# Hybrid attention layer on eight cores: the last own pieces and the sliding attention move from the tail into the middle

## The chip, the cores and the metric

The kernel runs on all 8 cores of one Trainium2 chip. Every core computes 128 of the 1024 token rows and talks to no other core. The metric is the device time in microseconds (us) of the slowest core.

## What is computed

One decoder layer with two attention branches, batch 1, 1024 tokens, width 2048, everything in float32:

```python
h = layer_norm(x) * (1 + scale) + shift            # shift, scale, gate from c @ w_ada + b_ada
fq, fk, fv, flog, sq, sk, sv, g_fox, g_swa, m_fox, m_swa = split(h @ w_in)
o_fox = forgetting_attention(fq, fk, fv, flog, b_f)         # 8 heads of 128, causal, all keys
o_swa = sliding_window_attention(sq, sk, sv, sinks)         # 16 query heads of 64, 4 key heads, window 128
y_fox = (o_fox * silu(g_fox)) @ w_br_fox
y_swa = (o_swa * silu(g_swa)) @ w_br_swa
merged = sigmoid(m_fox) * y_fox + sigmoid(m_swa) * y_swa
z = ALPHA * x + gate * (merged @ w_out)
out = layer_norm(z) * ln_g + ln_b
```

## The kernel before, in words

**Precision.** A float32 product is made of three TensorE matmuls. Each operand is split in a high part (rounded to the matmul's type) and a low part (the rest), and hi*hi, hi*lo and lo*hi are summed (`products`, `unit`). Activations are split once; weights are split as they stream in: ScalarE (ACT) copies the high part (`split_hi`, L613), VectorE (DVE) subtracts to get the low part (`split_lo`, L890), and in the late part of the kernel GpSimd (POOL) does every third low part (L595).

**Pieces.** The weight stream is a list of pieces of 128x512 numbers (256 KB), loaded in pairs by SP's queue (L552) into raw buffers. Kinds of pieces:
- `("K", h, c)` and `("V", h, c)`: a quarter of the key or value projection of head h, for all 1024 tokens. 24 matmuls of 512 columns (`unit_chunk`, L1262). Four chunks make a head's K or V.
- `("own", job, c)`: a projection for the core's own 128 tokens, 3 matmuls of 512 columns (L1251 to L1253). A job is mostly 16 pieces: fq0, fq1 (queries), gf0, gf1 (fox gate), sq0, sq1, sk, sv, gs0, gs1 (sliding attention and its gate), m0 to m7 (merge gates).
- `("gate", cg, r)`: DVE multiplies it by a column of c; TensorE has no part in it.
- `("yf", n, c)`, `("ys", n, c)`, `("out", n, c)`: the branch outputs and the output projection, 32, 32 and 64 pieces.

**Order.** `make_schedule` writes the order of all pieces by hand, with tasks behind some of them; every engine walks the same list `ALL`. There are three stages after the opening:
- the middle: units of heads 1 to 7, each followed by own pieces (4 behind every unit chunk), and gate pieces for heads 3 to 6. Attention of head h-1 (`v_turn`, `scores`, `p_turn`, `p_v`) hangs behind own pieces in head h's K chunks;
- the tail (`TAIL_FILL`): 64 own pieces (m4 to m7) with the attention of head 7 and the whole sliding attention (`s_load`, `s_turn`, four groups of `s_scores`, `s_p_turn`, `s_p_v`) between them;
- the end phase (`END`): 32 yf, 32 ys and 64 out pieces.

**How far ahead.** ACT and DVE split `AHEAD` = 3 positions ahead of the position whose tasks they do, later up to 8 (`REACH`). A task of ACT or DVE at position p therefore stands in their queues behind the split of p+3 and ahead of the split of p+4:

```python
if p < TAIL + AHEAD + 3:
    for q in ahead:
        split_hi(q)
for task, *args in after:
    if task in tasks:
        tasks[task](*args)
```

In the tail and the end phase `LATER` holds some of these tasks back by 1 to 6 positions. It has no effect before `TAIL`.

**Memory.** h (hi and lo, 16 blocks of 1024) fills most of the on-chip memory until the last unit of head 7. Results that must wait (gates, sq, sk, sv) are written to DRAM (`stage`) through a buffer `staging` of two halves and read back later (`fetch`). Each core has 7 raw buffers of a pair once h's second half is dead, and 13 once the last own piece has been used.

**ScalarE's functions.** `scores` and `s_scores` use Exp, the gates' `own_out` uses Sigmoid (L742, L744).

## Time and profile before

| what | us |
|---|---|
| median of 3 runs | 942.95 (940.28 to 943.03) |
| the profiled execution | 944.63 |
| its span on the slowest core (core 4) | 942.9 |
| spans of all cores | 925.4 to 942.9 |
| TensorE busy | 857.3 (91%) |
| VectorE busy | 549.7 (58%) |
| ScalarE busy | 416.9 (44%) |
| GpSimd busy | 95.2 (10%) |
| HBM traffic | 188.88 MB read, 6.29 MB written |

The profile gives busy times as a union over the span of one core. A busy TensorE is one that has a matmul in flight, so a half-rate clock shows as busy too; the granted clock of a stretch (1.00 is 2.4 GHz, 0.50 is 1.2 GHz) has to be read beside it.

### The profile page before, as it was taken

What the parts mean: (1) busy time and instruction counts of PE and PEld (TensorE: products, weight loads), DVE (VectorE), ACT (ScalarE), POOL (GpSimd) and SP (SyncE); (2) the same over time, 40 slices, a digit from 0 to 9 for tenths busy, and PEclk for the clock granted to TensorE, in tenths of its full rate; (3) what the DMA queues carried; (4) which work ended last, traced back from release to release, by engine and by line L of the source; (5) the groups of instructions that cost most, each with busy time, mean ns of one, the idle gap of its engine ahead of it and who ended that gap; (6) DMA issues with size and microseconds to landing.
All of it is one profiled execution on the core that took longest, in us unless ns stands there. A gap on an engine that the chain in (4) does not pass through costs nothing.

```text
span 942.9 us, 14144 instructions; the slowest of 8 cores (925.4 to 942.9 us)
## 1 busy us (share of the span) xinstructions
PE 857.3 (91%) x4332; PEld 661.3 (70%) x4332; DVE 549.7 (58%) x772; ACT 416.9 (44%) x693; POOL 95.2 (10%) x83
## 2 busy tenths in 40 slices
PE   4989999998999999999999999999977789986883
PEld 1566666676888887889888778878855568755662
DVE  3556555385545564554366555534445884786995
ACT  3532222344535443442344345345347774554771
POOL 1000000000000000000000000000012231453560
PEclk9889999998999999999999999999998887899997
DMA  8999964343344566665466665644469663699971
GB/s 237 333 343 335 296 232 161 113 144 112 115 152 145 161 210 210 214 207 170 143 198 194 207 212 192 211 167 144 157 195 321 222 234 123 222 330 310 336 264 45
DMA packets 56200, 196.09 MB, mean 208 GB/s; under 512 B 6064, under 2 KB 6712, under 8 KB 53824
## 3 DMA queue, kind: packets, MB, share of 16 engines
q1 hardware_dynamic: 49216, 181.52, 58.8%
q10 hardware_dynamic: 6912, 13.68, 4.2%
q8 instruction: 37, 0.61, 0.3%
q14 instruction: 35, 0.29, 0.1%
HBM read 188.88 MB, written 6.29 MB: 207 GB/s over the span
## 4 chain that ended last, share of the span: by engine, by line
PE 72%; DMA 12%; DVE 7%; issue 3%; ACT 3%; SPq 1%; ACTq 1%; DVEq 0%; POOL 0%; POOLq 0%
PE units L1262 34%; DMA late_f<-w_main 9%; PE own_bank L1251 6%; PE own_bank L1253 6%; PE own_bank L1252 6%; PE turn_bank L1276 3%; DMA x_raw<-x_turned 2%; DVE w_lo L890 2%; PE own_bank L1262 1%; PE units L1251 1%; PE units L1253 1%; PE units L1252 1%; PE score_banks L1262 1%; PE score_banks L1246 1%; DVE late_r L890 1%
## 5 line engine op out<-in xcount | busy, mean ns | idle before, releaser
L890 DVE TENSOR_TENSOR w_lo<-w_raw,w_hi 128x512 fp32r<-128x512 f32 x281 | 192.9, 710 | 211.9 <-ACT w_hi L613 210.0
L613 ACT CAST w_hi<-w_raw 128x512 fp32r<-128x512 f32 x287 | 171.0, 621 | 214.2 <-PE units L1262 123.6
L1262 PE MATMUL units<-h_hi,w_hi 128*128 128x512 f32 x480 | 155.0, 404 | 1.2 <-DVE h_lo L964 1.2
L1262 PE MATMUL units<-h_lo,w_hi 128*128 128x512 f32 x480 | 151.7, 397 | 0.0
L1262 PE MATMUL units<-h_hi,w_lo 128*128 128x512 f32 x480 | 151.7, 397 | 0.0
L1251 PE MATMUL own_bank<-w_hi,h_hi 128*128 128x512 f32 (+1 forms) x253 | 102.2, 404 | 8.3 <-DVE w_lo L890 7.0
L1262 PEld LDWEIGHTS units<-h_hi,w_lo 128*128 128x128 f32 x480 | 90.7, 189 | 22.2
L1262 PEld LDWEIGHTS units<-h_lo,w_hi 128*128 128x128 f32 x480 | 90.8, 189 | 22.0
L1262 PEld LDWEIGHTS units<-h_hi,w_hi 128*128 128x128 f32 x480 | 87.4, 190 | 21.0 <-issue 3.0
L1253 PE MATMUL own_bank<-w_hi,h_lo 128*128 128x512 f32 (+1 forms) x253 | 98.4, 389 | 0.0
L1252 PE MATMUL own_bank<-w_lo,h_hi 128*128 128x512 f32 (+1 forms) x253 | 98.4, 389 | 0.0
L1251 PEld LDWEIGHTS own_bank<-w_hi,h_hi 128*128 128x128 f32 x253 | 48.6, 192 | 23.0 <-issue 13.9
L1253 PEld LDWEIGHTS own_bank<-w_hi,h_lo 128*128 128x128 f32 x253 | 48.9, 193 | 10.5
L1252 PEld LDWEIGHTS own_bank<-w_lo,h_hi 128*128 128x128 f32 x253 | 49.0, 194 | 9.6 <-issue 1.0
L582 POOL MEMSET late_r<- 128x1024 f32 x1 | 1.0, 962 | 519.5 <-PE units L1262 519.5
L613 ACT CAST late_r<-late_f 128x512 fp32r<-128x512 f32 x72 | 41.9, 619 | 23.6 <-PE own_bank L1253 7.2
L890 DVE TENSOR_TENSOR late_r<-late_f,late_r 128x512 fp32r<-128x512 f32 x44 | 39.7, 924 | 21.4 <-ACT late_r L613 20.7
L1085 DVE SCALAR_TENSOR_TENSOR gate_acc<-w_raw,c_sb,gate_acc 128x512 f32<-128x512 f32 x60 | 44.9, 749 | 11.0 <-DMA w_raw<-w_main 7.8
L890 DVE TENSOR_TENSOR w_lo<-late_f,w_hi 128x512 fp32r<-128x512 f32 x46 | 44.0, 990 | 11.7 <-ACT w_hi L613 11.3
L595 POOL TENSOR_TENSOR late_r<-late_f,late_r 128x512 fp32r<-128x512 f32 x28 | 39.5, 1412 | 67.6 <-ACT late_r L613 67.6
L656 ACT ACTIVATE h_hi<-work,mod 128x1024 fp32r<-128x1024 f32 x16 | 18.4, 1152 | 52.5 <-DVE work L944 52.5
L613 ACT CAST w_hi<-late_f 128x512 fp32r<-128x512 f32 x60 | 35.1, 618 | 13.2 <-DMA late_f<-w_main 8.1
(306 smaller groups left out, 1310.0 us busy)
## 6 DMA issues: line engine op xcount, KB each, us to landing
w_raw<-w_main SPq DMA_DIRECT2D x192, 512.0 KB, 4.6
late_f<-w_main SPq DMA_DIRECT2D x66, 512.0 KB, 13.5
ada_ring<-w_ada_tiles SPq DMA_DIRECT2D x11, 2048.0 KB, 15.4
ada_more<-w_ada_tiles SPq DMA_DIRECT2D x5, 2048.0 KB, 16.8
x_raw<-x_turned SPq DMA_DIRECT2D x8, 1024.0 KB, 16.7
staged<-staging ACTq DMA_DIRECT2D x20, 256.0 KB, 2.3
late_f<-staged ACTq DMA_DIRECT2D x18, 256.0 KB, 12.6
w_raw<-w_start SPq DMA_DIRECT2D x8, 384.0 KB, 18.3
```

The costliest lines, as they stand in the source:

```text
L582: nc.gpsimd.memset(late_r1[:, 0:4, MID].bitcast(F32), 0.0)
L595: nc.gpsimd.tensor_tensor(slot_lo[w_slot(w)], raw, slot_hi[w_slot(w)].bitcast(F32), ALU.subtract).then_inc(S["pool_lo"], 1)
L613: nc.scalar.copy(slot_hi[w_slot(w)], raw).then_inc(S["piece_hi"], 1)
L656: nc.scalar.activation(h_hi[:, k, :], work[:, k % 2, :], ACT.Identity, bias=mod[:, 0, k:k + 1]).then_inc(S["h_hi_ready"], 1)
L890: tt(slot_lo[w_slot(w)], raw, slot_hi[w_slot(w)].bitcast(F32), ALU.subtract).then_inc(S["piece_lo"], 1)
L1085: ins = stt(out=gate_acc[:], in0=raw, scalar=c_sb[:, r:r + 1], in1=gate_acc[:], op0=ALU.mult, op1=ALU.add)
L1246: return nc.tensor.transpose(dst, src, ident[:])
L1251: mm(dst, s_hi, m_hi_, start=start, stop=False, skip_group_check=True)
L1252: mm(dst, s_hi, m_lo_, start=False, stop=False, skip_group_check=True)
L1253: return mm(dst, s_lo, m_hi_, start=False, stop=stop, skip_group_check=True)
L1262: last = mm(banks[a], w, h[:, k, halves[a]], start=(k == 0 and part == 0), stop=(stop and part == 2))
L1276: last = mm(T[g:g + 32, 0:2 * P], c_sb[:, r:r + 1].broadcast_to([P, 32]), ada_tile(k)[:, r, :], start=(r < 4), stop=(r >= KD - 4), skip_gr ...
```

## The change

What it does:
- `OWN_JOBS` has a new order, and all 272 own pieces stand in the middle. Each of 48 unit chunks (K and V of heads 1 to 7 without K of head 1 and V of head 7) is followed by 5 to 8 of them. The four chunks of V of head 7 stand last, with no own pieces behind them.
- The sliding attention's four groups go behind own pieces in the V chunks of heads 3 to 6. Its inputs are read back from DRAM once for each group (four reads of at most 128 KB), and its tiles share memory and PSUM banks with the fox attention (`v_hi`, `v_lo`, `pt_hi`, `pt_lo`, `scratch`, `T`, `SB`).
- gf0 and gf1 stay on the chip (`gfx`).
- The tail is gone. The attention of head 7 goes behind ys pieces, ys comes ahead of yf.
- 14 low parts near the start of the middle are made by POOL. The raw buffers, spare slots and end-phase tiles have new places; 7 raw buffers are there from V of head 7's first chunk and 13 from its second.
- `LATER` holds back fewer tasks.

```diff
-OWN_JOBS = ["fq0", "fq1", "gf0", "gf1", "sq0", "sq1", "sk", "sv", "gs0", "gs1"] + [f"m{n}" for n in range(8)]
+OWN_JOBS = ["fq0", "fq1", "sq0", "sk", "sv", "gs0", "gf0", "gf1", "sq1", "gs1"] + [f"m{n}" for n in range(8)]
-TAIL_FILL = 4 * KD
-    units = [(kind, h, c) for h in range(1, FOX_HEADS) for kind in "KV" for c in range(UNIT_PIECES) if (kind, h) != ("K", 1)]
-    blocks = (len(left) - TAIL_FILL) // KD
+    units = [(kind, h, c) for h in range(1, FOX_HEADS) for kind in "KV" for c in range(UNIT_PIECES)
+             if (kind, h) not in (("K", 1), ("V", FOX_HEADS - 1))]
+    blocks = len(left) // KD
+            if c == 3 and 3 <= head <= 6:
+                late = late + [("s_load", head - 3)]
+        elif 3 <= head <= 6:
+            early = {0: [("s_turn", head - 3)], 1: [("s_scores", head - 3)]}.get(c, [])
+            late = {1: [("s_p_turn", head - 3)], 2: [("s_p_v", head - 3)]}.get(c, [])
...
+    for c, tasks in enumerate(([("og_f",)], [("fox_turn", 0), ("swa_turn", 0)],
+                               [("fox_turn", 1), ("swa_turn", 1), ("end_load", "m")], [("v_out", 7), ("end_load", "last m")])):
+        put(("V", FOX_HEADS - 1, c), *tasks)
...
+LATE_TASKS = {("ys", 0, 4): [("v_turn", 7, 0)], ("ys", 1, 0): [("v_turn", 7, 1)], ("ys", 1, 3): [("scores", 7)],
+              ("ys", 2, 3): [("p_turn", 7)], ("ys", 2, 7): [("p_v", 7)], ("ys", 3, 2): [("end_load", "lng")],
+              ("ys", 3, 4): [("fox_turn", 2)], ("ys", 3, 6): [("end_load", "lnb")], ("yf", 0, 3): [("end_load", "x")]}
...
-TAIL = len(SCHEDULE) - TAIL_FILL
+TAIL = len(SCHEDULE) - 1
...
-POOL_LO = [w for w in range(POOL_FROM, len(W_ITEMS)) if w % 3 == 0]
+POOL_LO = [w for w in range(W_INDEX["V", 1, 0], W_INDEX["K", 2, 1]) if W_ITEMS[w][0] == "own" and w % 5 in (1, 3)]
+POOL_LO += [w for w in range(TAIL_W, len(W_ITEMS)) if w % 3 == 0]
...
-LATER = {"scalar": {"scores": 3, "s_scores": 4},
-         "vector": {"v_turn": 1, "p_turn": 1, "fox_turn": 1, "s_turn": 1, "s_scores": 1, "s_p_turn": 1, "swa_turn": 1, "y_out": 6}}
+LATER = {"scalar": {"scores": 3}, "vector": {"v_turn": 1, "p_turn": 1, "fox_turn": 1, "y_out": 1}}
```

The new `s_load` and `s_turn` of ACT, and what its `s_scores` does (the same four exponentials and the sinks' as before):

```python
def s_load(G):
    ...
    act.dma_start(sq_raw[:], staged_d[STAGE_OF["own_out", f"sq{half}"]][:, cols]).then_inc(L["sq"], 16)
    ...
def s_scores(G):
    act.wait_ge(S["s_max_ready"], G + 1)
    for i in range(4):
        w = s_w[:, i, :]
        nc.scalar.activation(w, w, ACT.Exp, bias=s_neg_max[:, i:i + 1], accum_out=s_sum[:, i:i + 1])
    nc.scalar.activation(s_sink[:], s_sink[:], ACT.Exp).then_inc(S["s_exp_done"], 1)
```

How rows move. **ACT, the exponentials of the sliding attention.** Before, in the tail, for the first of the groups. L613 is the split's high part, L744 and L825 the sigmoid and the exponentials (`late_f` holds the scores):

```order
L613 CAST late_r<-late_f 128x512 [waits raw_loaded_3,piece_used]
L613 CAST w_hi<-late_f 128x512 [waits raw_loaded_3,piece_used]
L825 ACTIVATE late_f,s_sum<-late_f,s_neg_max 128x256 [waits s_max_ready]
L825 ACTIVATE late_f,s_sum<-late_f,s_neg_max 128x256 x3
L828 ACTIVATE s_sink<-s_sink 128x4
L613 CAST w_hi<-late_f 128x512 [waits raw_loaded_4,piece_used] x2
L613 CAST w_hi<-late_f 128x512 [waits raw_loaded_5,piece_used]
```

Now, in V of head 4 (second group), around its chunk 1. L633 is the high part of a split, L769 a sigmoid of a gate, L853 the exponentials (`scratch` holds the scores):

```order
L769 ACTIVATE staging<-own_bank 128x512 [waits piece_used,staged_out_0]
L633 CAST w_hi<-w_raw 128x512 [waits raw_loaded_2,piece_used] x2
L633 CAST w_hi<-w_raw 128x512 [waits raw_loaded_0,piece_used]
L784 DMA staged<-staging 128x512 [waits own_read]
L633 CAST w_hi<-w_raw 128x512 [waits raw_loaded_0,piece_used]
L853 ACTIVATE scratch,s_sum<-scratch,s_neg_max 128x256 [waits s_max_ready]
L853 ACTIVATE scratch,s_sum<-scratch,s_neg_max 128x256 x3
L854 ACTIVATE s_sink<-s_sink 128x4
L633 CAST w_hi<-w_raw 128x512 [waits raw_loaded_1,piece_used] x2
```

The exponentials stood four positions behind their scores in a stretch where splits ran up to 8 ahead; they now stand at the position of the scores, behind the split of the third own piece after it and ahead of the fourth's.

**DVE, the same place in the change.** L914 is the low part of a split, L1153 to L1162 mask and maximum of the sliding scores, L1117 a gate piece, L1166 and L1171 belong to `s_p_turn`:

```order
L914 TENSOR_TENSOR w_lo<-w_raw,w_hi 128x512 [waits piece_hi] x4
L1153 SCALAR_TENSOR_TENSOR scratch<-dist,score_banks 128x256 [waits ss_done]
L1153 SCALAR_TENSOR_TENSOR scratch<-dist,score_banks 128x256 x3
L1160 TENSOR_REDUCE s_neg_max<-scratch 128x4 [waits ss_read]
L1161 TENSOR_TENSOR s_neg_max<-s_neg_max,neg_sinks 128x4 [waits dve_step]
L1162 TENSOR_TENSOR s_sink<-s_neg_max,sinks_sb 128x4 [waits dve_step]
L914 TENSOR_TENSOR w_lo<-w_raw,w_hi 128x512 [waits piece_hi] x2
L1117 SCALAR_TENSOR_TENSOR gate_acc<-w_raw,c_sb,gate_acc 128x512 [waits raw_loaded_2,gate_added] x2
L1166 TENSOR_TENSOR s_inv<-s_sum,s_sink 128x4 [waits s_exp_done]
```

The `x4` ahead of the scores are the group's own pieces 0 to 3, the `x2` behind them its own piece 4 and the next unit chunk.

**ACT, the start of the end phase in the change.** L788 reads the merge gates back, L723 is `v_out` of head 7:

```order
L788 DMA late_f<-staged 128x512 [waits staged_out_1]
L633 CAST late_r<-late_f 128x512 [waits raw_loaded_3,piece_used] x2
L723 COPY scratch<-units 128x1024 [waits piece_used,p_turned]
L788 DMA late_f<-staged 128x512 [waits piece_used,staged_out_0]
L788 DMA late_f<-staged 128x512 [waits staged_out_1]
L788 DMA late_f<-staged 128x512 [waits staged_out_0] x2
L633 CAST late_r<-late_f 128x512 [waits raw_loaded_4,piece_used] x2
```

The copy and four reads stand between the splits of the fourth and the fifth ys piece.

## Rows read from the trace of the kernel before

**Rows 1.** Windows: length, busy PE, PEld, DVE, ACT, POOL, PE clock, DMA share, GB/s.
```profile
265.00:690.50 425.50, 424.15 (x2027) 345.15 (x2026) 222.22 (x337) 176.98 (x292) 0.00 (x0) 1.00 0.56 182
693.30:807.20 113.90, 89.78 (x411) 72.16 (x411) 71.38 (x115) 69.51 (x139) 28.15 (x22) 0.84 0.69 227
807.20:868.90 61.70, 52.12 (x214) 37.95 (x213) 48.22 (x55) 36.31 (x65) 28.68 (x19) 0.97 0.91 294
868.90:928.70 59.80, 48.17 (x197) 36.20 (x195) 51.19 (x54) 37.05 (x64) 32.04 (x21) 0.97 0.74 256
928.70:942.90 14.20, 0.14 (x1) 0.00 (x0) 8.52 (x17) 1.49 (x2) 0.00 (x0) 0.58 0.21 74
820.00:910.00 90.00, 71.40 (x292) 51.77 (x290) 76.61 (x84) 55.55 (x100) 48.32 (x33) 0.98 1.00 330
```

**Rows 2.** PE's waits in the tail: us in total, times, longest.
```profile
PE own_bank L1251 <- ACT staging L744: 13.6, 4, 5.6
```

**Rows 3.** Timeline of PE in the middle: first matmuls of two own pieces in a row.
```profile
568.71 0.40 PE L1251 MATMUL own_bank<-w_hi,h_hi 128*128 128x512 f32 x1
569.41 0.39 PE L1251 MATMUL own_bank<-w_hi,h_hi 128*128 128x512 f32 x1
```

**Rows 4.** Timeline of PE in the tail: p_v, s_p_v, s_p_turn, each with the next piece.
```profile
731.67 0.30 PE L1251 MATMUL turn_bank<-v_hi,pt_hi 128*128 128x128 f32 x1
...
734.37 0.45 PE L1251 MATMUL own_bank<-late_r,h_hi 128*128 128x512 f32 x1
...
762.31 0.19 PE L1251 MATMUL units<-late_r 128*128 128x64 f32 x1
...
764.90 0.48 PE L1251 MATMUL own_bank<-late_r,h_hi 128*128 128x512 f32 x1
...
767.74 1.03 PE L1246 MATMUL units<-ident,late_f 128*128 128x128 f32 x8
768.53 0.48 PE L1251 MATMUL own_bank<-w_hi,h_hi 128*128 128x512 f32 x1
```

**Rows 5.** Timeline in the middle: scores of head 5, then DVE, ACT and the next splits.
```profile
561.12 0.40 PE L1447 MATMUL score_banks<-cum_rows,pick 72*128 72x512 f32 x1
...
563.11 0.62 PE L1262 MATMUL units<-h_hi,w_hi 128*128 128x512 f32 x2
...
563.38 1.23 DVE L1049 TENSOR_REDUCE neg_max<-score_banks 128x1 f32<-128x1024 f32 x1 [0.28 <-PE score_banks L1253]
...
564.68 1.28 ACT L715 ACT_TABLE_LOAD   x1 [4.24 <-DVE neg_max L1049]
...
567.08 1.65 ACT L613 CAST w_hi<-w_raw 128x512 fp32r<-128x512 f32 x3
...
567.79 3.29 DVE L890 TENSOR_TENSOR w_lo<-w_raw,w_hi 128x512 fp32r<-128x512 f32 x5 [3.19 <-ACT w_hi L613]
```

**Rows 6.** Timeline in the tail: the sliding attention's first group on DVE and ACT.
```profile
740.17 1.40 DVE L1126 SCALAR_TENSOR_TENSOR late_f<-late_f,units 128x256 f32<-128x256 f32 x4
...
743.34 0.16 DVE L1135 TENSOR_TENSOR s_sink<-s_neg_max,sinks_sb 128x4 f32<-128x4 f32 x1
...
743.58 1.28 ACT L825 ACT_TABLE_LOAD   x1 [4.59 <-DVE s_sink L1135]
...
746.95 1.64 ACT L613 CAST w_hi<-late_f 128x512 fp32r<-128x512 f32 x3
```

**Rows 7.** Timeline of PE and window 215:220.7 (columns of Rows 1): a wait in the middle.
```profile
215.04 0.76 PE L1251 MATMUL own_bank<-w_hi,h_hi 128*128 128x512 f32 x1 [3.55 <-DVE w_lo L890]
...
215.00:220.70 5.70, 5.66 (x13) 4.46 (x14) 3.64 (x6) 2.26 (x3) 0.00 (x0) 0.50 0.60 184
```

**Rows 8.** Transfers: reads of staged results in the tail, and page part 6 for whole run.
```profile
DMA to landing us min/median/max: 4.9/10.8/19.8
...
w_raw<-w_main SPq DMA_DIRECT2D x192, 512.0 KB, 4.6
...
staged<-staging ACTq DMA_DIRECT2D x20, 256.0 KB, 2.3
```

More of the change, by code:

```diff
@@ L142 @@
 for _p, (_item, _tasks) in reversed(list(enumerate(SCHEDULE))):
-    ALL[_p + STAGE_LATER][1].extend([("stage",) + t for t in _tasks if t[0] in ("own_out", "gate_out") and t[1] not in Q_JOBS])
+    for _t in _tasks:
+        if _t[0] in ("own_out", "gate_out") and _t[1] not in KEPT_JOBS:
+            ALL[_p + (1 if _t[1] == "m7" else STAGE_LATER)][1].insert(0, ("stage",) + _t)
 POSITION = {item: p for p, item in enumerate(ITEMS)}
@@ L440, in build @@
         st_out = [sem(f"staged_out_{i}") for i in range(2)]
-        L = {n: sem("loaded_" + n) for n in ("small", "flw", "valid", "gfx", "sq", "sk", "sv", "gs", "x", "gate",
+        L = {n: sem("loaded_" + n) for n in ("small", "flw", "valid", "sq", "sk", "sv", "gs", "x", "gate",
                                              "gate_bias", "lng", "lnb")}
@@ L540, in _ @@
                         continue
[L542 to L546 removed]
+                    if before is None:
+                        last_v_wait(sp, 0 if slot < RAW_SLOTS + TAIL_SLOTS else 1)
                     elif before < 0:
@@ L596, in _ @@
                                             ).then_inc(S["pool_lo"], 1)
+                for w in POOL_LO:
+                    if w < TAIL_W:
+                        pool_split(w)
+                for G in range(4):
+                    pool.wait_ge(S["pv_done"], G + 3)
+                    nc.gpsimd.memset(kz_hi.bitcast(F32), 0.0)
+                    nc.gpsimd.memset(kz_lo.bitcast(F32), 0.0).then_inc(S["zeroed"], 1)
+                for w in POOL_LO:
+                    if w >= TAIL_W:
+                        pool_split(w)
             @block.scalar
@@ L706, in v_turn @@
                         act.wait_ge(S["pv_done"], h)
+                    if half == 0 and 3 <= h <= 6:
+                        act.wait_ge(S["spv_done"], h - 2)
                     nc.scalar.copy(v_hi[:, 4 * half:4 * half + 4, :], T[:].rearrange("p (j d) -> p j d", j=4)
@@ L1102, in s_turn @@
-                def s_turn(_):
-                    for half in range(2):
-                        dve.wait_ge(S["sq_hi_ready"], half + 1)
-                        tt(sq_lo[:, half], U[:, 2 + half, :].rearrange("p (j t) -> p j t", j=4),
-                           sq_hi[:, half].bitcast(F32), ALU.subtract).then_inc(S["sq_ready"], 1)
-                    dve.wait_ge(S["kz_hi_ready"], 2)
+                    own_read_wait(dve, "gf1")
+                    dve.wait_ge(S["o_read"], FOX_HEADS - 1)
+                    early = o_fox[:, 0:(FOX_HEADS - 1) * P]
@@ new lines, in og_f, with fox_turn, s_turn @@
+                    tt(early, early, gfx[:, 0:(FOX_HEADS - 1) * P], ALU.mult).then_inc(S["og_ready"], 1)
+                def fox_turn(part):
+                    dve.wait_ge(S["og_f_hi_ready"], part + 1)
+                    bank, blocks = fox_parts[part]
+                    tt(og_f_lo[:, blocks, :], bank, og_f_hi[:, blocks, :].bitcast(F32), ALU.subtract).then_inc(S["og_f_ready"], 1)
+                def s_turn(G):
+                    if G == 0:
+                        dve.wait_ge(S["far_ready"], 1)
+                        own(ts(dist[:, 0, :], dist[:, 0, :], prev_far[:], None, ALU.add))
+                    dve.wait_ge(S["kz_hi_ready"], 2 * G + 2)
@@ L1481, in gate_out, with fox_turn @@
                     last.then_inc(S["gate_summed"], 1)
-                def fox_turn(half):
-                    pe.wait_ge(S["og_ready"], 1)
-                    dst = T[:] if half == 0 else SB[:, 0, :]
-                    if half == 1:
+                def fox_turn(part):
+                    if part == 0:
+                        pe.wait_ge(S["og_ready"], 1)
+                    if part == 2:
+                        pe.wait_ge(S["o_read"], FOX_HEADS)
                         pe.wait_ge(S["pt_ready"], 2 * FOX_HEADS)
-                    for j in range(4):
-                        last = turn(dst[:, j * P:(j + 1) * P], o_fox[:, (4 * half + j) * P:(4 * half + j + 1) * P])
+                    bank, blocks = fox_parts[part]
+                    for j in range(blocks.stop - blocks.start):
+                        n = blocks.start + j
+                        last = turn(bank[:, j, :], o_fox[:, n * P:(n + 1) * P])
                     last.then_inc(S["fox_turned"], 1)
```

358 lines of the change are left out of this document (173 added, 185 removed).

## The prediction

> **What bounds the kernel now.** I read the windows by stage first. From 265 to 690.5 PE is busy for 424.2 of 425.5 us at a granted clock of 1.00, while DVE and ACT are busy for about half of it and DMA for 0.56: the middle is PE's alone. The tail (693.3 to 807.2) is not: in 113.9 us PE is busy for 89.8, at a clock of 0.84. The end phase (807.2 to 928.7, 121.5 us) leaves PE idle for 9.6 + 11.6 = 21.2 us, with DMA at 1.00 and 330 GB/s from 820 to 910 and DVE busy for 76.6 of those 90 us. The finish after the last matmul takes 14.2 us [rows 1]. PE's waits say why the tail is slow: 13.6 us in four waits for ACT, which reads the own bank only when its queue gets there [rows 2]. So work taken out of the tail and put into the middle should cost its PE time at full clock and nothing else, if the middle's other engines keep up. That "if" is the whole question, and I read it from the timelines.
>
> **The change, part by part.** I write it against the profiled execution, 944.6 us.
>
> *Removed:* the tail, 113.9 us [rows 1].
>
> *Own pieces in the middle:* 64 more. Two of them start 0.70 us apart there [rows 3], so 64 x 0.70 = 44.8 us, all on the path, since PE is the bound. For its next piece PE needs one ACT copy (a third of 1.65) and one low part on DVE (3.29 / 5 = 0.66 us) [rows 5]: a shade less than 0.70, so longer runs of own pieces can be fed, but nothing is caught up in them.
>
> *Sliding attention in the middle:* per group on PE: six 512-column matmuls for the scores, twice what an own piece takes, 1.4 us; eight transposes 767.74 to 768.53, 0.8; s_p_v 762.31 to 764.90, 2.6 [rows 4]; two transposes 0.2. That is 5.0 us, four times 20.0. Fifteen transposes of both branches' outputs come ahead of the end phase, at 0.1 each 1.5 us.
>
> *The new wait.* The scores of a group stand behind own piece 0 of V's chunk 1. The mask, maximum and exponentials stand in DVE's and ACT's queues ahead of the split of own piece 4, as the order shows. After the scores PE has own pieces 1 to 3, 3 x 0.70 = 2.1 us, and then waits for that split. The chain, from rows: DVE starts 0.27 us after PE's end (563.11 to 563.38, rows 5); from the first mask to the start of the last small operation plus its 0.16 us are 743.50 - 740.17 = 3.3 us; ACT from its table load to the next split 746.95 - 743.58 = 3.4 us, 0.1 us after DVE [rows 6]; split high to split low 0.7 us and the low part 0.66 [rows 5]; I estimate 0.15 us more to PE's start. Together 8.6 us, less 2.1: PE stands still for 6.5 us. The fox attention's scores don't cost this, because a unit chunk of 5.6 us (563.11 to 568.71) stands behind them and its chain (561.12 is their start, 567.79 the first low part) ends inside it [rows 3, 5]. A standstill also costs clock. After 3.55 us without work PE ran from 215.04 to 220.7 at a clock of 0.50 [rows 7]; 5.66 us of work at half rate instead of full is about 2.7 us lost (matmuls 0.23 apart against 0.43). I take that for each: 4 x (6.5 + 2.7) = 36.8 us. Every exponential here follows a sigmoid of a gate (gf0, gs1, m2, m4), so the table load is in all four.
>
> The bounds of one such wait: from below the 2.1 us cover could grow if own piece 4 were split by then, which the order excludes, so below I take the chain without a table load and without the slow spell, 5.2 us, four times 20.8; from above, 9 us of wait and a spell twice as long, 14.4, four times 58.
>
> The Trainium skill bears on this place ("ScalarE: Activation LUTs", section "What ACT_TABLE_LOAD costs"): a switch costs a load of 1283 ns and a drain of 1380 ns. The trace agrees on the load, 1.28 us, but between DVE's maximum and the load it shows no more than 0.1 us [rows 5, 6]. By the page's sum each of the four waits would be 1.4 us longer.
>
> *Small ones:* `s_turn` puts five small splits on DVE and ACT ahead of own piece 4; by the same reckoning about 0.5 us over the cover, four times 2. sk now ends inside a run of own pieces, so PE waits once for ACT's copy, 1 us. Together 3. POOL's 14 early splits I cost at nothing: they shorten waits of DVE around the forget gate (3.55 us at 215.04, rows 7) by less than one split each, and lengthen neighbours of DVE a little. The exponentials' and sigmoids' table loads elsewhere lie beside unit chunks of 5.6 us.
>
> Sum of the middle: 44.8 + 20.0 + 1.5 + 36.8 + 3.0 = 106.1 us for the 113.9 removed: -7.8.
>
> *The end phase.* It gains head 7's attention: on PE v_turn 0.9, scores 2.0 (561.12 to 563.11), transposes 0.8, p_v 2.7 (731.67 to 734.37) [rows 4, 5], 6.4 us, and loses 0.8 of transposes. If none of today's 21.2 us of waits came back it would take 121.5 - 21.2 + 5.6 = 105.9; if all did, 127.1. DMA: 128 pieces are 33.6 MB, merge gates 2.1, x and gate 2.1, the two layer-norm rows 2.1, together 39.9. At 330 GB/s [rows 1] that is 121 us, but the buffers are free from the end of V's first chunk, three unit chunks or 16.8 us earlier, and a pair is already there: last landing some 102 us into the phase. Today 33.4 MB (294 x 61.7 + 256 x 59.8) pass in it, so DMA forces nothing new. DVE has 48.2 + 51.2 = 99.4 us of work now [rows 1] and some 4 more. ACT starts it with v_out and four reads between two splits, where PE has four pieces, 2.8 us. I take the middle, 117: -4.5 us. Finish unchanged.
>
> Total -12.3: 944.6 becomes 932.3. The median of the runs shown lies 1.7 us below the profiled execution, so the forecast is **931 us**. A measurement of this kernel tells about 0.3%, 2.8 us, from no change.
>
> **Rivals.**
> - *The staged reads come late (slower).* Each group's inputs are now read from DRAM one unit chunk ahead. Between ACT's four issues and PE's first use lie p_v, a unit chunk and an own piece, less the issues: about 7 us. In the tail such reads landed after 4.9 to 19.8, median 10.8 us [rows 8]. At the median PE would wait 3.8 us and run slow for 2.7 more: four times 6.5 is 26, time 957. For it: the queue is refilling three raw buffers just then. Against: the middle's DMA is busy for 0.56 and its pairs land in 4.6 us, stores in 2.3 [rows 1, 8]. It decides from about 8 us of landing time on.
> - *The end phase keeps all its waits.* Then 127.1 instead of 117, time 941, no measurable change. For it: ACT and DVE must now serve head 7's chain in the same queues that feed PE. Against: 13 raw buffers from the start.
> - *The new waits are mostly not there*, because ACT or DVE get to own piece 4 by a way I don't see. Without the 36.8 us: 894; with half of them 912. The order speaks against it.
> - *A table switch costs its drain too.* If ACT stood still before each of the four loads for as long again as a load takes, 1.28 us [rows 6], that were 5.1 us in all, time 936. The rows show no such gap. The Trainium skill's page named above is the rule behind this case.
>
> That the change doesn't do what it says is excluded by the order of the rows.
>
> **How the numbers follow.** Forecast 0.60 (own range 920, with no slow spell behind the waits, to 940, with 11.5 us for each wait and spell), late reads 0.12, all waits kept in the end phase 0.13, waits absent 0.10, drained table switches 0.05. Faster by over 0.3% (below 940.1): 0.59 of the forecast's, 0.10, 0.05 and 0.03 of the end phase's, 0.77. Within 0.3%: 0.01 and 0.08 of the end phase's and 0.01 of the late reads', 0.10. Slower: 0.11 of the late reads' and 0.02 of the end phase's, 0.13. The range is 912 to 944: it leaves out the late reads and the half of the absent waits that lies below 912, and some of the end phase's, no more than 0.2.
>
> **What would show it.** In the changed profile PE should have four waits of 6 to 7 us on a low part of DVE, at own piece 4 of V's chunk 1 in heads 3 to 6, each with a table load and four exponentials just ahead in ACT's rows and a stretch at half clock behind it. The last V chunk should end near 799, the last matmul near 916. No wait of PE on ACT's reading of the own bank above 1 us should be left. Waits of PE on `sq_raw` would show the late reads; an end phase of 127 us the second rival; a middle without the four waits would prove the chain wrong.

## The result, and the profile after

The changed kernel is slower: 968.66 us median (967.73 to 1047.68, 5 runs) against 942.95 (940.28 to 960.03, 5 runs on the same chip), ratio 1.0276 (95% interval 1.0252 to 1.0300). I had forecast 931, with 944 as the upper end. In some executions a pair of cores stands at a granted clock of 0.81 for 50 us and more: the ratios leave out the executions that are clearly longer by it, but e1, e2 and e3 below have such a pair in every one, and where I read a trace, I read a core without such a stretch unless I say otherwise.

Windows of the changed kernel, on its slowest core (columns of [rows 1]): the start of the middle, the rest of it up to the last V chunk's end, the end phase, the finish, and the densest part of the end phase.

```profile
178.00:265.00 87.00, 73.10 (x292) 55.77 (x290) 47.49 (x64) 34.80 (x57) 16.65 (x12) 0.92 0.42 137
265.00:828.30 563.30, 522.19 (x2475) 423.17 (x2474) 299.38 (x482) 254.15 (x444) 5.26 (x9) 0.97 0.56 179
828.30:953.00 124.70, 105.60 (x452) 81.08 (x450) 104.36 (x117) 78.73 (x138) 60.43 (x41) 0.96 0.84 277
953.00:967.00 14.00, 0.10 (x1) 0.00 (x0) 8.53 (x17) 1.49 (x2) 0.00 (x0) 0.59 0.20 75
880.00:940.00 60.00, 51.88 (x222) 39.29 (x220) 58.00 (x63) 43.67 (x75) 34.92 (x24) 1.00 0.92 304
```

The tail is gone, and with it its four waits for ACT's reading of the own bank [rows 2]. But the middle, which had PE busy for 424.2 of 425.5 us [rows 1], now has 41 us without work in 563. The last V chunk ends at 828.3 where I had 799.4, the end phase takes 124.7 us where I had 117, the finish 14.0 (14.2). Of PE's waits for ACT's reading of the own bank one of 0.9 us is left, the one that the prediction put at 1. The three differences are the whole miss against the profiled execution (968.7 against 932.3): 28.9 + 7.7 - 0.2 = 36.4 us.

To see where the middle loses, I cut PE's timeline at the first matmul of each unit chunk and take from each piece 5.6 us for the chunk, 0.70 for each own piece and the PE times of its tasks as the prediction has them. What is left is the loss. It comes to 29.9 us before and 96.4 after. The prediction has 39.8 more, the trace 66.5; that is 26.7 of the 28.9 us by which the last V chunk ends late, and the remaining 2.2 I did not place:

| place | loss before | after | predicted rise |
|---|---|---|---|
| chunks 1 and 2 of V 3 to V 6 (sliding scores, and the slow clock behind) | under 1 | 31.9 + 3.4 | 36.8 |
| V 1,0 to K 2,0 (forget gate) | 9.5 | 20.1 | 0 |
| chunk 2 of K 3 to K 6 (fox transposes) | 0 | 7.2 | 0 |
| chunk 0 of V 3 to V 6 (`s_turn`) | under 1 | 5.5 | 2 |
| all others | 19 to 20 | 28.3 | 1 |

(The 3.4 us of the V chunks 2 are counted with the waits, because a part of the slow clock falls there: with the waits out of chunk 1, in e1 below, these chunks lose less than 0.1 us each.)

The four waits that the prediction described are there. PE's timeline, own piece 4 behind chunk 1 of V 3 to V 6:

```profile
423.00 0.77 PE L1274 MATMUL own_bank<-w_hi,h_hi 128*128 128x512 f32 x1 [6.34 <-DVE w_lo L914]
523.38 0.77 PE L1274 MATMUL own_bank<-w_hi,h_hi 128*128 128x512 f32 x1 [6.28 <-DVE w_lo L914]
629.16 0.77 PE L1274 MATMUL own_bank<-w_hi,h_hi 128*128 128x512 f32 x1 [6.28 <-DVE w_lo L914]
730.90 0.77 PE L1274 MATMUL own_bank<-w_hi,h_hi 128*128 128x512 f32 x1 [6.28 <-DVE w_lo L914]
```

The timeline of the third one on DVE and ACT, and a window right behind it:

```profile
620.90 1.42 DVE L1153 SCALAR_TENSOR_TENSOR scratch<-dist,score_banks 128x256 f32<-128x256 f32 x4 [0.68 <-PE score_banks L1276]
...
624.01 0.16 DVE L1162 TENSOR_TENSOR s_sink<-s_neg_max,sinks_sb 128x4 f32<-128x4 f32 x1
624.25 1.28 ACT L853 ACT_TABLE_LOAD   x1 [4.83 <-DVE s_sink L1162]
...
627.62 1.12 ACT L633 CAST w_hi<-w_raw 128x512 fp32r<-128x512 f32 x2
628.32 1.29 DVE L914 TENSOR_TENSOR w_lo<-w_raw,w_hi 128x512 fp32r<-128x512 f32 x2 [4.15 <-ACT w_hi L633]
```

```profile
629.20:634.00 4.80, 4.80 (x16) 4.02 (x17) 3.51 (x8) 2.01 (x4) 0.00 (x0) 0.50 0.44 124
```

Read it from the bottom: PE starts at 629.16 on a low part whose high part ACT could only begin at 627.62, when its exponentials were done. The table load starts 0.08 us after DVE's last small operation ends (624.17), so ACT makes no further stop ahead of the load here. The Trainium skill ("ScalarE: Activation LUTs", section "What ACT_TABLE_LOAD costs") states a drain of 1380 ns beside the load; as an estimate from that figure each wait would have been 7.7 us, and the trace does not agree. Behind the wait the granted clock is 0.50, the level of 1.2 GHz, for some 5 us.

What the prediction did not have is seen in the same way around the forget gate. PE's timeline there, and the other engines' just ahead of the second wait:

```profile
228.60 0.77 PE L1274 MATMUL own_bank<-w_hi,h_hi 128*128 128x512 f32 x1 [4.41 <-DVE w_lo L914]
...
239.71 1.21 DVE L1053 TENSOR_TENSOR fg_z<-fg_z,fg_mid 8x1024 f32<-8x1024 f32 x1 [1.24 <-ACT fg_mid L700]
241.01 1.04 ACT L702 CAST cum_rows<-fg_mid 8x1024 fp32r<-8x1024 f32 x1 [1.40 <-DVE fg_z L1053]
242.14 1.04 ACT L704 CAST cum_rows<-fg_z 8x1024 fp32r<-8x1024 f32 x1
243.21 2.18 ACT L633 CAST w_hi<-w_raw 128x512 fp32r<-128x512 f32 x4
243.97 1.26 POOL L603 TENSOR_TENSOR w_lo<-w_raw,w_hi 128x512 fp32r<-128x512 f32 x1 [11.62 <-ACT w_hi L633]
...
245.38 0.76 PE L1274 MATMUL own_bank<-w_hi,h_hi 128*128 128x512 f32 x1 [5.96 <-POOL w_lo L603]
```

The forget gate's steps (`fg`) are a chain that goes back and forth between DVE and ACT, eight steps behind the last own piece of a chunk. ACT gets to the next split at 243.21, and the low part that PE waits for, 1.26 us on POOL, comes on top. Before, the longest wait in this stretch was 3.55 us [rows 7].

### The profile page after: what moved, and what is told of

Read it like the earlier page. It is cut to its first block, busy times and chain, and to the rows that moved or that the text cites. A ratio compares the mean times of both kernels' runs of the same rounds, so it can differ in the third digit from the quotient of the medians.

```text
span 967.1 us, 14239 instructions; the slowest of 8 cores (959.6 to 967.1 us)
## 1 busy us (share of the span) xinstructions
PE 858.5 (89%) x4332; PEld 660.6 (68%) x4332; DVE 555.3 (57%) x791; ACT 425.3 (44%) x708; POOL 90.2 (9%) x85
## 4 chain that ended last, share of the span: by engine, by line
PE 64%; DVE 12%; DMA 9%; issue 6%; ACT 6%; ACTq 1%; SPq 1%; POOL 0%; DVEq 0%; POOLq 0%
PE units L1285 31%; DMA w_raw<-w_main 6%; PE own_bank L1274 5%; PE own_bank L1276 4%; PE own_bank L1275 4%; DVE w_lo L914 4%; PE turn_bank L1299 3%; DMA x_raw<-x_turned 3%; ACT w_hi L633 2%; PE score_banks L1269 2%; PE own_bank L1285 1%; DVE late_r L914 1%; PE units L1274 1%; PE score_banks L1285 1%; PE units L1275 1%
## 5 line engine op out<-in xcount | busy, mean ns | idle before, releaser
L914 DVE TENSOR_TENSOR w_lo<-w_raw,w_hi 128x512 fp32r<-128x512 f32 x319 | 221.4, 719 | 229.3 <-ACT w_hi L633 228.2
L633 ACT CAST w_hi<-w_raw 128x512 fp32r<-128x512 f32 x335 | 198.4, 621 | 229.8 <-PE units L1285 110.0
L1274 PE MATMUL own_bank<-w_hi,h_hi 128*128 128x512 f32 (+1 forms) x288 | 118.8, 413 | 50.9 <-DVE w_lo L914 42.9
L1275 PE MATMUL own_bank<-w_lo,h_hi 128*128 128x512 f32 (+1 forms) x288 | 113.0, 392 | 0.0
L1276 PE MATMUL own_bank<-w_hi,h_lo 128*128 128x512 f32 (+1 forms) x288 | 113.0, 392 | 0.0
L1285 PEld LDWEIGHTS units<-h_lo,w_hi 128*128 128x128 f32 x480 | 91.6, 191 | 22.3
L1117 DVE SCALAR_TENSOR_TENSOR gate_acc<-w_raw,c_sb,gate_acc 128x512 f32<-128x512 f32 x60 | 45.0, 749 | 12.2 <-DMA w_raw<-w_main 8.8
L603 POOL TENSOR_TENSOR late_r<-late_f,late_r 128x512 fp32r<-128x512 f32 x21 | 30.8, 1468 | 144.7 <-ACT late_r L633 144.7
L914 DVE TENSOR_TENSOR w_lo<-late_f,w_hi 128x512 fp32r<-128x512 f32 x35 | 34.2, 1010 | 5.7 <-ACT w_hi L633 5.0
L633 ACT CAST late_r<-late_f 128x512 fp32r<-128x512 f32 x53 | 31.4, 620 | 12.0 <-PE units L1276 9.1
L914 DVE TENSOR_TENSOR late_r<-late_f,late_r 128x512 fp32r<-128x512 f32 x32 | 31.3, 1016 | 7.4 <-ACT late_r L633 7.1
L633 ACT CAST w_hi<-late_f 128x512 fp32r<-128x512 f32 x47 | 27.5, 621 | 11.7 <-PE own_bank L1276 5.2
```

The source lines that it names most:

```text
L603: nc.gpsimd.tensor_tensor(slot_lo[w_slot(w)], raw, slot_hi[w_slot(w)].bitcast(F32), ALU.subtract).then_inc(S["pool_lo"], 1)
L633: nc.scalar.copy(slot_hi[w_slot(w)], raw).then_inc(S["piece_hi"], 1)
L914: tt(slot_lo[w_slot(w)], raw, slot_hi[w_slot(w)].bitcast(F32), ALU.subtract).then_inc(S["piece_lo"], 1)
L1117: ins = stt(out=gate_acc[:], in0=raw, scalar=c_sb[:, r:r + 1], in1=gate_acc[:], op0=ALU.mult, op1=ALU.add)
L1274: mm(dst, s_hi, m_hi_, start=start, stop=False, skip_group_check=True)
L1275: mm(dst, s_hi, m_lo_, start=False, stop=False, skip_group_check=True)
```

## The experiments

My theory after reading the trace: the middle's losses are chains of tasks in DVE's and ACT's queues, with too little PE work between a task and the first split behind it. Rivals: POOL's early splits disturb the forget gate; long runs of own pieces cost by themselves; the end phase is bound by DVE, or by DMA.

### First four: one edit each, and three together

*e1_scores_late*: the sliding scores go behind the last own piece of V's chunk 0.

```diff
-            early = {0: [("s_turn", head - 3)], 1: [("s_scores", head - 3)]}.get(c, [])
-            late = {1: [("s_p_turn", head - 3)], 2: [("s_p_v", head - 3)]}.get(c, [])
+            early = {0: [("s_turn", head - 3)]}.get(c, [])
+            late = {0: [("s_scores", head - 3)], 1: [("s_p_turn", head - 3)], 2: [("s_p_v", head - 3)]}.get(c, [])
```

> The scores of each sliding group stand behind the last own piece of V's chunk 0 instead of behind the first of chunk 1, so that the unit chunk of 5.6 us stands between them and the next own pieces. Theory (chain without cover): the four waits of 6.3 us on a low part of DVE and the slow clock behind them, together 31.9 us in the changed kernel's trace, are gone; no wait above 2 us at these places; time 936 to 942. Rival (the middle's ACT and DVE are short of time in any place): the wait only moves to the next own pieces, less than 10 us are gained, time above 958.

*e2_no_pool*: no early splits on POOL.

```diff
-POOL_LO = [w for w in range(W_INDEX["V", 1, 0], W_INDEX["K", 2, 1]) if W_ITEMS[w][0] == "own" and w % 5 in (1, 3)]
-POOL_LO += [w for w in range(TAIL_W, len(W_ITEMS)) if w % 3 == 0]
+POOL_LO = [w for w in range(TAIL_W, len(W_ITEMS)) if w % 3 == 0]
```

> The 14 low parts near the start of the middle go back from POOL to DVE. Theory (POOL's early splits disturb the forget gate's steps and make PE wait for a late low part): PE's waits of 4.4 and 6.0 us at 228.6 and 245.4 shrink, the stretch up to K 2,0 loses some 10 us less, the time falls by 4 to 10 us, to 959 to 965. Rival (DVE needs the relief, since two runs of 8 own pieces stand there): the time stays within 2 us of 968.7 or rises.

*e3_even*: even runs.

```diff
+    groups = [len(left) * (i + 1) // len(units) - len(left) * i // len(units) for i in range(len(units))]
```

> The 272 own pieces are dealt out as 5, 6, 6 behind all 48 unit chunks instead of 5 to 8. Theory (long runs drain the three raw buffers and outrun the splits): the losses at the six runs of 8 (two at the start, K 3,2, K 3,3, K 5,3, V 5,0) shrink, 3 to 8 us less, 961 to 966. Rival (the waits belong to the chains in front, not to the length of a run): within 2 us of 968.7, since one own piece beyond the fourth meets the same wait.

*e4_all3*: all three.

> The three edits of the kernels before this one together: scores behind V's chunk 0, no early splits on POOL, even runs. If the causes are separate, as the theory has it, the gains add up to 35 to 48 us: 921 to 934, faster than the kernel before. Rival (they overlap, or the end phase and the losses behind s_turn and p_turn keep the time up): 938 to 945, no better than the kernel before.

Measured against the kernel before: e1 967.7 us, ratio 1.0276 (1.0226 to 1.0325); e2 996.8, 1.0377 (1.0337 to 1.0418); e3 996.9, without a usable ratio; e4 985.1, 1.0424 (1.0363 to 1.0485). By these numbers the theory had fallen: no gain from e1. The cores say something else. Two cores of e1, each with its span and mean clock, and PE's windows of either (columns: length, busy PE, PE clock, DMA share, GB/s):

```profile
core 0: 964.2 us, clock 0.940
core 2: 942.4 us, clock 0.972
```

```profile
core 0: us, PE busy (x), PEclk, DMA share, GB/s
250.00:380.00 130.00, 129.11 (x630) 0.81 0.40 133
...
core 2: us, PE busy (x), PEclk, DMA share, GB/s
250.00:380.00 130.00, 125.71 (x679) 1.00 0.47 156
```

Core 2 is 17 us or more faster than the changed kernel's cores (960 to 967); cores 0 and 1 stand at 0.81 from 246 to 394, behind the waits around the forget gate, and lose that again. Every one of e1's six runs had a pair of cores with a mean clock of 0.92 to 0.94, those behind its ratio too. So e1 doesn't settle anything by its time, but on core 2 the four segments lose 19.1 us instead of 31.9, and the last V chunk ends at 805.0 (on the changed kernel's eight cores at 821 to 829). That is 13 us of the 31.9 that were expected to go, and waits above 2 us are still there. Why not all: the prediction's chain of 8.6 us is longer than a unit chunk of 5.6, and heads 3 and 6 still lose 3.7 to 3.9 each. In heads 4 and 5, which lose 5.9 each, a job ends at V's chunk 0, and its sigmoid with a table load of its own stands in front. Timeline of core 2:

```profile
496.29 1.28 ACT L769 ACT_TABLE_LOAD   x1 [1.88 <-PE own_bank L1276]
...
498.89 1.40 DVE L1153 SCALAR_TENSOR_TENSOR scratch<-dist,score_banks 128x256 f32<-128x256 f32 x4
...
507.25 0.60 PE L1274 MATMUL own_bank<-w_hi,h_hi 128*128 128x512 f32 x1 [4.12 <-DVE w_lo L914]
```

The scores ended at 497.37, a unit chunk of 5.6 us followed, and the chain took 9.9.

e2, read on core 4: V 1,0 to K 2,0 lose 21.6 us (20.1 with POOL), and the last V chunk ends at 826.0. POOL's early splits are not the cause. In e3 (core 2) that stretch falls to 13.8, but the last V chunk ends 8 us later than in the changed kernel. PE's waits on e3's slowest core say why:

```profile
PE own_bank L1271 <- DVE staging L1100: 10.9, 2, 7.9
PE own_bank L1271 <- ACT staging L768: 10.3, 6, 3.9
```

The 16 pieces of a job no longer end where a run ends, so PE stands at the next job's first piece until the own bank has been read. The groups of 5, 5, 6 and 8, 8 avoid that; my edit had mixed two things. e4 has the same fault (last V chunk at 827.5 on core 3).

### The chain, the runs and the forget gate, one at a time

*f1_no_exp*: a shorter chain. The kernel leaves out the sliding attention's exponentials, with their table load, and the distance term, so its output is not the layer's; it is there for its time alone.

```diff
-                    for i in range(4):
-                        w = s_w[:, i, :]
-                        nc.scalar.activation(w, w, ACT.Exp, bias=s_neg_max[:, i:i + 1], accum_out=s_sum[:, i:i + 1])
-                    nc.scalar.activation(s_sink[:], s_sink[:], ACT.Exp).then_inc(S["s_exp_done"], 1)
+                    nc.scalar.copy(s_sum[:], s_neg_max[:])
+                    nc.scalar.copy(s_sink[:], s_sink[:]).then_inc(S["s_exp_done"], 1)
...
-                        slope = 2.0 ** (-8.0 * (HEAD_ORDER[4 * G + i] + 1.0) / SWA_HEADS)
+                        slope = 0.0
```

> The sliding attention's four exponentials a group, their table load and the distance term are left out (ACT copies two small tiles instead), its matmuls and everything else stay. Theory (the wait at own piece 4 is the length of the chain less its cover): the chain is shorter by 1.3 us of table load and 2.0 us of exponentials, the four waits fall from 6.3 to about 3.0 us, and the loss at each from 7.9 to 3 to 4.5 us; the last V chunk ends 14 to 20 us earlier on a core without a long stretch at a reduced clock. Rival (another engine's queue or the raw buffers hold own piece 4 back): waits above 5 us, less than 6 us gained.

*f2_four*: four own pieces from V 3 on, 48 in one run at the end.

```diff
+    groups = groups[:16] + [4] * (len(units) - 16)
...
+    while left:
+        own()
```

> From V of head 3 on only 4 own pieces stand behind a unit chunk, as in the kernel before; the 48 that are left over come in one run ahead of the last unit; the sliding attention stays in the middle. Theory (a fifth to eighth own piece meets splits that stand behind a chain or lack a raw buffer): the losses at p_turn (1.3 to 1.6 us in K's chunk 2), at s_turn (1.2 to 1.5) and s_p_v in heads 4 to 7 fall to about 0, 10 us less in the middle, while the four waits of 6.3 us stay, now ahead of the next unit chunk; the run of 48 at the end costs 34 us plus some 5 for DMA and 2 to 4 for job ends. Total within 5 us of 968.7. Rival (those losses belong to the tasks, not to the run): they stay as they are, total 972 to 980.

*f4_spread_fg* (and *f5_before_spread*, the same in the kernel before): the steps dealt out.

```diff
-            late = [("fg", i) for _ in range(8) for i in [next(fg, None)] if i is not None]
+            steps = [("fg", i) for _ in range(8) for i in [next(fg, None)] if i is not None]
...
-            own(*(early if i == 0 else late if i == width - 1 else []))
+            spread = steps[len(steps) * i // width:len(steps) * (i + 1) // width] if head == 1 else []
+            own(*spread, *(early if i == 0 else late if i == width - 1 else []))
```

> The forget gate's 31 steps, which stand eight at a time behind the last own piece of each chunk of V 1, are dealt out over all its own pieces, one or two behind each. Theory (a block of eight steps holds the splits back, and runs of 8 and 5 own pieces have no cover for it): the loss from V 1,0 to K 2,0, 20 us in the changed kernel against 9.5 before, falls to 5 to 10, time 955 to 963. Rival (DVE and ACT are short of time there whatever the order, since 8 own pieces between units want 5.6 us of splits and the steps are added): the loss stays at 17 or more, the time within 3 us of 968.7.

> The same spreading alone in the kernel before, where four own pieces stand behind each chunk and the same stretch loses 9.5 us. Theory: 3 to 7 us less, 936 to 940. Rival (each step's hand-over between ACT and DVE now stands between the splits of every piece): no gain or up to 5 us slower.

f1: 956.4 us, ratio 1.0121 (1.0093 to 1.0148), 1.5% faster than the change. Two of its four waits, on PE:

```profile
421.44 0.77 PE L1272 MATMUL own_bank<-w_hi,h_hi 128*128 128x512 f32 x1 [3.19 <-DVE w_lo L912]
...
622.49 0.77 PE L1272 MATMUL own_bank<-w_hi,h_hi 128*128 128x512 f32 x1 [3.12 <-DVE w_lo L912]
```

3.1 to 3.2 us where 3.0 was expected from chain less cover, and the four segments lose 19.6 instead of 31.9. This is the test of the theory, and it holds: the wait shrinks by what the chain lost, so up to there nothing else keeps own piece 4 back. The gain is a little smaller than expected: the last V chunk should have ended 14 to 20 us earlier, and core against core it is 13 on average (3.5 to 21).

f2: 972.4 us, 1.0289 (1.0260 to 1.0318). With runs of four, chunk 2 of K 4 to K 6 loses nothing any more (-0.1 each, from 1.3 to 1.6 in the changed kernel). `s_turn`'s chunk 0 keeps 1.2 to 1.5: that loss belongs to the task. Chunk 2 keeps 0.6 to 1.3, since the waits in front of it are still there (chunks 1 lose 22.1 in all; the next thing PE waits at is now the transposes, 5.05 us for the exponentials in V 3). So half of the expectation missed. The run of 48 lost 22.3 us beyond its 33.6, not 7 to 9, with PE waiting 6.5 for the own bank and 8.4 for low parts, and ACT 18.1 for weights (749 to 807.5). A long run at the end of the middle is a dear place for own pieces.

f4: 1.0181 (1.0151 to 1.0210), 0.9% faster than the change. V 1,0 to K 2,0 lose 12.1 instead of 20.1. The same edit in the kernel before gives 944.65 against 943.97, ratio 0.9999 (0.9976 to 1.0022): with four pieces a chunk there were only 9.5 to get, and 8.5 are left. The eight steps in a block became dear through the runs of 8: shorter runs alone (e3, 13.8) give back nearly as much as spread steps alone (12.1).

### Both gains together, and the end phase

*g1_spread_late* is f4 with e1's edit. *g2_spread_late_pool* gives POOL two of five low parts in the end phase; *g3_pool_end* and *g4_before_pool* do that alone in the changed kernel and in the one before.

```diff
-POOL_LO += [w for w in range(TAIL_W, len(W_ITEMS)) if w % 3 == 0]
+POOL_LO += [w for w in range(TAIL_W, len(W_ITEMS)) if w % 5 in (1, 3)]
```

> The forget gate's steps spread over the own pieces, and the sliding scores behind V's chunk 0: the two edits that each shortened the middle of single cores (8 us, and 12 us at V's chunk 1). Theory (the two losses are separate): on a core without a long stretch at a clock of 0.81 the last V chunk ends at 798 to 806 (828 in the changed kernel) and the span is 934 to 943; the slowest core is 15 to 25 us above that where such a stretch falls, as with the scores moved alone, 955 to 968. Rival (the stretch came from the run of waits around the forget gate, which is gone here): all cores at 934 to 945, time 940 to 947.

> The same, and POOL makes two of five low parts in the end phase instead of one of three. Theory (DVE bounds the end phase: busy 58 of the 60 us from 880 to 940 in the changed kernel): 9 low parts fewer on DVE, the phase 2 to 5 us shorter than in the kernel before this. Rival (DMA bounds it, 39.9 MB at 325 GB/s are 123 us): within 1 us.

> The changed kernel with POOL's two of five in the end phase alone. Theory (DVE): last V chunk at 828 as before, last matmul 2 to 5 us earlier than 953, time 964 to 967. Rival (DMA): 967 to 969.5; and if POOL's low part (1.4 us against 0.7 on DVE) comes late for PE, 970 to 974.

> The kernel before with POOL's two of five in its tail and end phase, where DVE is busy for 77 of 90 us. Theory: DVE is no bound there, change within 2 us. Rival: its end phase too waits for DVE, 2 to 5 us faster.

g1: 948.5 us, 1.0046 (1.0025 to 1.0068). All cores of the profiled run lie between 938.2 and 945.3, as the rival said (its time is 1.5 us above the rival's range): with the waits around the forget gate smaller, the stretch at 0.81 was in no core of it. g2: 951.5, 1.0059 (1.0036 to 1.0082); g3: 971.9, 1.0276 (1.0254 to 1.0297), the same as the change; g4: 949.1, 1.0033 (1.0015 to 1.0050). In none of the three did more of POOL help. DVE's and POOL's groups show why, from 880 to 940 (columns: line, engine, operation, shapes, count, busy, mean ns). The changed kernel:

```profile
L914 DVE TENSOR_TENSOR w_lo<-late_f,w_hi 128x512 fp32r<-128x512 f32 x19 | 18.5, 1011 | 0.7 <-DVE late_f L1203 0.5 <-DVE z_stats L1218 0.2
L914 DVE TENSOR_TENSOR late_r<-late_f,late_r 128x512 fp32r<-128x512 f32 x16 | 14.3, 940 | 0.2 <-DVE late_f L1203 0.2
L603 POOL TENSOR_TENSOR late_r<-late_f,late_r 128x512 fp32r<-128x512 f32 x11 | 16.4, 1489 | 9.4 <-ACT late_r L633 9.4
```

g3, with more on POOL:

```profile
L914 DVE TENSOR_TENSOR w_lo<-late_f,w_hi 128x512 fp32r<-128x512 f32 x16 | 18.7, 1193 | 0.7 <-ACT late_r L633 0.3 <-DVE late_f L1203 0.3
L914 DVE TENSOR_TENSOR late_r<-late_f,late_r 128x512 fp32r<-128x512 f32 x15 | 17.1, 1193 | 0.0
L603 POOL TENSOR_TENSOR late_r<-late_f,late_r 128x512 fp32r<-128x512 f32 x10 | 16.6, 1671 | 4.5 <-ACT late_r L633 4.4
```

The same low part takes DVE 0.69 us in the middle with POOL idle, as the kernel before shows from 265 to 690:

```profile
L890 DVE TENSOR_TENSOR w_lo<-w_raw,w_hi 128x512 fp32r<-128x512 f32 x215 | 143.5, 689 | 173.5 <-ACT w_hi L613 172.2 <-issue 0.5
```

Beside POOL it takes 0.94 to 1.01 in the changed kernel, and 1.19 with more of POOL. That it is the overlap, and not the stage, shows inside one stage: from 820 to 910 of the kernel before, the 17 low parts of DVE that no instruction of POOL overlaps take 0.67 to 0.69 us, the 48 others 1.13 on average and up to 1.80. What POOL takes away, DVE gets back as slower work. The Trainium skill ("SBUF — State Buffer", section "Who interferes with whom") states that a DVE instruction with two inputs in SBUF contends with a GpSimd instruction that reads SBUF, and the one that issues second is blocked. The rows agree with it: both engines' low parts have two inputs there, and only those of DVE that overlap one of POOL's are slow.

### Less of POOL, two pieces more of cover, long runs elsewhere

*h1_two_before*: f4, and the scores two own pieces ahead of the last one of chunk 0.

```diff
+            two_before = [("s_scores", head - 3)] if kind == "V" and 3 <= head <= 6 and c == 0 and i == width - 3 else []
+            own(*spread, *two_before, *(early if i == 0 else late if i == width - 1 else []))
```

*h2_groups*: h1 with all runs of 8 at the end of the middle.

```diff
+    groups = [5, 5, 6] * 14 + [8] * 6
```

*h4_before_sixth* and *h5_sixth*: `w % 6 == 0` for `w % 3 == 0` in the late part of POOL's list, in the kernel before and in h2. *i1_no_early_pool* is h5 with e2's edit, *i2_early_scores* h5 with the scores where the change has them.

> Forget gate spread as before, and the sliding scores two own pieces ahead of the last one of V's chunk 0, so that two own pieces and a unit chunk (7.0 us) stand between them and the first split behind their chain. Theory (the loss is the chain less its cover): V's chunk 1 loses 1.4 to 3 us less in each of four heads than with the scores behind the last piece (4.5, 6.8, 5.2 and 3.5 there), 6 to 10 us in all, time 938 to 943. Rival (own_out, ahead of or behind the chain, sets it): under 3 us gained, 945 or more.

> The same, and the six runs of 8 own pieces move from V 1,0, V 1,1, K 3,2, K 3,3, K 5,3 and V 5,0 to the last six chunks with own pieces (V 6,2 to K 7,3); all others are 5, 5, 6, and every job still ends at the end of a run. Theory (a long run costs where a chain stands behind it): V 1,0 to K 2,0 lose 7 instead of 12 us, K 3,2 1.5 instead of 3.5, and the new places cost 1 to 3 at K 7,2; 4 to 6 us faster than h1. Rival (the loss follows the run of 8 wherever it stands): same as h1 within 2 us.

> The kernel before with every sixth low part on POOL in its late stages instead of every third. Theory (DVE's low part takes 0.69 us with POOL idle and 0.94 to 1.2 beside it, so POOL's help is given back): DVE's mean falls by some 0.1 us, the time stays within 3 us of before. Rival (POOL's help is needed): 5 to 10 us slower.

> h2 with every sixth low part on POOL in the end phase instead of every third. Theory as for the kernel before this: within 3 us of h2. Rival: 5 to 10 us slower than h2.

> h5 without the early low parts on POOL. Theory (they neither cost nor save, since DVE's steps and splits slow down beside POOL by what they save): within 2 us of h5. Rival (they disturb): 2 to 5 us faster. Other rival (they help): 2 to 5 us slower.

> h5 with the sliding scores back behind own piece 0 of V's chunk 1, as in the change. Theory: the four waits of 6.3 us and their slow clock are back, V's chunk 1 loses 32 us instead of 10, time 950 to 957. Rival (the place is worth nothing on the slowest core, as the move alone seemed to say): 932 to 938.

| kernel | median us | ratio to the kernel before | V's chunks 1 lose | last V chunk ends |
|---|---|---|---|---|
| the change | 968.7 | 1.0276 (1.0252 to 1.0300) | 31.9 | 828.2 |
| g1 | 948.5 | 1.0046 (1.0025 to 1.0068) | 20.0 | 802.4 |
| h1 | 939.3 | 0.9953 (0.9935 to 0.9970) | 13.6 | 799.3 |
| h2 | 935.2 | 0.9898 (0.9866 to 0.9931) | 11.8 | 793.9 |
| h5 | 932.6 | 0.9869 (0.9839 to 0.9899) | 10.3 | 797.6 |
| i1 | 930.3 | 0.9856 (0.9837 to 0.9876) | 9.8 | 793.5 |
| i2 | 951.2 | 1.0076 (1.0051 to 1.0101) | 30.9 | 815.9 |
| h4 | 940.6 | 0.9963 (0.9944 to 0.9981) | - | - |

(The two right columns are of one core of one execution; the last V chunk's end differs by 8 us or more between cores. Medians are from several chips; the ratios are each to the kernel before on the same chip.)

h1 against g1: two pieces more of cover are worth 6.4 us at the place and 9 in time, as expected. h2 is 4 us faster than h1, as expected in size but not in place: V 1,0 to K 2,0 lose 12.5 as before, while K 3,2 falls from 4.2 to 0.5 and K 7,2, now with 8 pieces, loses 1.1. With the steps spread, shorter runs give the forget gate nothing more. i2 is the cleanest price of the scores' place: its ratio is 0.0207 above that of h5, 19.5 us of 943, and the two kernels differ in nothing else. h2, h5 and i1 are not told apart in pairs: the intervals of neighbours overlap.

h4 beats the kernel before by 0.37%, 3.5 us, with one changed number; the expectation, within 3 either way, was missed by a little. DVE's two largest groups from 820 to 910, of the kernel before (core 4):

```profile
L890 DVE TENSOR_TENSOR w_lo<-late_f,w_hi 128x512 fp32r<-128x512 f32 x25 | 29.2, 1202 | 2.1 <-ACT w_hi L613 1.8 <-DVE late_f L1180 0.3
L890 DVE TENSOR_TENSOR late_r<-late_f,late_r 128x512 fp32r<-128x512 f32 x25 | 22.9, 940 | 7.5 <-ACT late_r L613 7.1 <-DVE late_f L1180 0.2 <-DVE z_stats L1195 0.2
```

and of h4 (core 0), with the window of that stretch (columns of [rows 1]):

```profile
L890 DVE TENSOR_TENSOR late_r<-late_f,late_r 128x512 fp32r<-128x512 f32 x33 | 25.7, 815 | 6.2 <-ACT late_r L613 5.9 <-DVE z_stats L1195 0.2 <-DVE late_f L1180 0.2
L890 DVE TENSOR_TENSOR w_lo<-late_f,w_hi 128x512 fp32r<-128x512 f32 x31 | 22.1, 752 | 2.0 <-ACT w_hi L613 1.6 <-ACT late_r L613 0.2 <-DVE late_f L1180 0.2
```

```profile
820.00:910.00 90.00, 76.05 (x313) 57.26 (x314) 77.02 (x107) 57.31 (x102) 22.76 (x16) 0.98 1.00 327
```

Fourteen more low parts in these two groups, and 4.3 us less of DVE. In 90 us PE is busy for 76.1 instead of 71.4 [rows 1].

## Why the prediction was wrong

- **What bounds the kernel** was read rightly, and its "if the middle's other engines keep up" was the point. I answered it from 0.55 + 0.66 us of splits per own piece against 0.70 on PE, which says only that a run can be fed once it is level. It leaves 0.04 us per piece to make up for any task in between, and the change puts more tasks into the middle and a unit chunk of cover only every 5 to 8 pieces.
- **The new waits**: mechanism, places and size were right, 6.3 us measured for 6.5. With the slow clock behind them they cost 35.3 us in all for 36.8. f1 shows the mechanism, i2 its price in device time.
- **The forget gate** is the step that failed by most: I cited the 3.55 us wait there and only asked what POOL's splits do to it. POOL was right at nothing (e2, i1). The own pieces that the change puts there, 32 for 20 and 8 for 4 in two chunks, cost 10.6 us with the steps in blocks of eight; f4 takes 8 us of that back. What failed is thus the overlap: the prediction let own pieces in the middle cost PE their 0.70 us each and nothing else, and had no term for the splits that come late behind these steps.
- **Fox transposes in K's chunk 2**: absent from the prediction, 7.2 us. In f2 they are gone with runs of four. The length of the run is not all of it: in h2, K 4,2 still has five pieces and loses nothing on any core, where it lost 0.7 to 1.3 in the changed kernel. Whether the low part or the missing raw buffer comes first is open: at 582.86 ACT had waited 1.89 us for weights.
- **`s_turn`**: 5.5 us for 2; a term that was mis-sized. It stays with runs of four, so it belongs to the task. The rest of the middle's miss, some 8 us, is spread over segments with under 2 each and was not taken apart.
- **The end phase**: 124.7 us for 117. I took a middle between two bounds 21 us apart, with the row that spoke for the upper end in hand (DVE busy for 76.6 of 90 us [rows 1]). The case "keeps all its waits" (127.1, given 0.13) was nearer. That DVE's own pace depends on POOL's share is shown by g3 and h4; how much of the phase is DMA's (a share of 0.92 from 880 to 940) isn't settled, nor is the cause of the 7.7 us.
- **The rivals**: staged reads never came late, no drained table load was seen, the four waits were there. None of them held what happened, the sum of several unpriced small losses. The one that ends slower should have been "each task in the middle costs 1 to 2 us once the runs are longer": some 20 places at 1 to 2 us are 20 to 40.
- **The range**: my bounds for the known waits were wide (20.8 to 58), and the places that I costed at nothing had no upper bound at all. Most of the miss stood there.

## What to carry to other kernels

A stage where one engine is busy for 99.7% hides what its feeders spend; before more work goes in, count each task in the feeders' queues against the cover behind it, and place a chain so that all the work of the bounding engine up to the first split behind it is longer than the chain. Here the place of one task among its neighbours was worth 19.5 us, and with that, the steps spread and POOL cut to a sixth, the change is 1.3 to 1.4% faster than the kernel before instead of 2.8% slower. A part of that is not the change's: POOL cut to a sixth makes the kernel before 0.4% faster too (h4), and against h4 the gain is some 0.9%. Keep the job ends at the run ends when you even out anything.
